# A new home and an earlier place in the queue for the memory's values in a hybrid decoder layer

**Profile.** How to read it: one execution, slowest core, us unless ns; L and a number is a source line. 1 busy time by engine, 2 the same in 40 slices (tenths; PEclk the granted TensorE clock), 3 DMA queues, 4 the chain that set the end, 5 groups by cost and what they waited for, 6 DMA issues and landing times.

```text
span 971.5 us, 16821 instructions; the slowest of 8 cores (964.7 to 971.5 us)
## 1 busy us (share of the span) xinstructions
PE 917.5 (94%) x5152; PEld 448.3 (46%) x5152; DVE 493.6 (51%) x896; ACT 423.1 (44%) x739; POOL 145.0 (15%) x261
## 2 busy tenths in 40 slices
PE   5887999999999879999999999999999999999996
PEld 1444565445445434444444444444444444444444
DVE  4358588587575856677774111332111342222377
ACT  4678978977878645555542111001111001111343
POOL 5033232222322331000020000000000000000000
PEclk9989999999999989999999999999999999999998
DMA  8994398553551684200246221322123221000036
GB/s 165 185 205 130 67 141 233 111 87 100 117 93 38 105 162 83 45 1 1 44 65 110 44 34 32 48 32 36 28 44 45 41 38 20 1 1 1 1 120 228
DMA packets 41555, 74.81 MB, mean 77 GB/s; under 512 B 3968, under 2 KB 9856, under 8 KB 41344
## 3 DMA queue, kind: packets, MB, share of 16 engines
q0 software_dynamic: 25488, 45.79, 30.3%
q1 hardware_dynamic: 15984, 27.96, 8.9%
HBM read 109.41 MB, written 9.44 MB: 122 GB/s over the span
## 4 chain that ended last, share of the span: by engine, by line
PE 80%; DVE 7%; DMA 5%; issue 4%; ACT 2%; SPq 1%; DVEq 0%; ACTq 0%
PE PS L943 31%; PE PS L523 14%; PE PS L469 10%; PE PS L823 5%; PE PS L613 5%; PE PS L913 4%; DMA X<-xT 3%; PE PS L482 2%; DVE H L1353 2%; PE PS L556 1%; DMA XVT<-kvs 1%; DVE X L1803 1%; PE PS L731 1%; DMA T<-pos 1%; PE PS L713 1%
## 5 line engine op out<-in xcount | busy, mean ns | idle before, releaser
L943 PE MATMUL PS<-HTF,W 128*128 128x512 bf16 x1408 | 304.9, 379 | 0.7 <-DVE HTF L1353 0.7
L943 PEld LDWEIGHTS PS<-HTF,W 128*128 128x128 bf16 x1408 | 137.7, 98 | 167.2 <-issue 1.4
L1318 ACT ACTIVATE GS<-PS 128x512 f32<-128x512 f32 x88 | 52.5, 597 | 345.2 <-PE PS L943 345.2
L1774 DVE TENSOR_TENSOR HID<-PS,GS 128x512 bf16<-128x512 f32 x88 | 60.8, 691 | 230.3 <-PE PS L943 229.2
L1824 POOL DMA_DIRECT2D W<-wu x174 | 93.4, 546 | 544.8 <-PE PS L943 186.6
L469 PE MATMUL PS<-H,W 128*128 128x512 bf16 x576 | 137.0, 381 | 9.9 <-DVE H L1353 5.4
L523 PE MATMUL PS<-HID,W 128*128 128x512 bf16 x480 | 103.9, 379 | 0.0
L1440 DVE TENSOR_TENSOR X<-PS,X 128x512 f32<-128x512 f32 x96 | 65.9, 689 | 71.9 <-PE PS L523 59.2
L469 PEld LDWEIGHTS PS<-H,W 128*128 128x128 bf16 x576 | 53.2, 98 | 72.4 <-issue 18.9
L523 PEld LDWEIGHTS PS<-HID,W 128*128 128x128 bf16 x480 | 47.0, 98 | 56.6
L613 PE MATMUL PS<-XO,W 128*128 128x512 bf16 x256 | 59.8, 379 | 0.6 <-DVE XO L1700 0.6
(11 more groups left out here) (151 smaller groups left out, 1059.1 us busy)
## 6 DMA issues: line engine op xcount, KB each, us to landing
W<-wu POOLq DMA_DIRECT2D x158, 256.0 KB, 5.8
X<-xT SPq DMA_DIRECT2D x12, 1024.0 KB, 12.5
yT<-X SPq DMA_DIRECT2D x6, 1024.0 KB, 4.2
W<-wu POOLq DMA_DIRECT2D x16, 224.0 KB, 3.4
X<-xT SPq DMA_DIRECT2D x8, 256.0 KB, 8.0
yT<-X SPq DMA_DIRECT2D x8, 256.0 KB, 2.2
T<-pos SPq DMA_DIRECT2D x4, 256.0 KB, 6.8
MEMX<-memT SPq DMA_DIRECT2D x1, 1024.0 KB, 38.1
```

The costliest lines, as they stand in the source:

```text
L943: mm = pe.matmul(M.PS[pb][:, :], lhsT=w[:, c * 128:(c + 1) * 128], rhs=M.HTF[g][:, c, :], start=c == 0, stop=c == 7)
L1318: act.activation(out=M.GS[pair % 2][:, :], in_=M.PS[pa][:, :], func=AF.Silu).then_inc(*T["act_gate"].tick())
L1774: dve.tensor_tensor(out=M.HID[:, jj, g * G:(g + 1) * G], in0=M.PS[pa + 1][:, :], in1=M.GS[pair % 2][:, :], op=ALU.mult).then_inc(*T["dve_m ...
```

**Starting point.**

- time, median of 3 executions: 971.52 us
- profiled execution: 972.86 us
- its span (slowest core): 971.5 us
- spans of the eight cores: 964.7 to 971.5 us
- PE busy: 917.5 us (94%)
- DVE busy: 493.6 us (51%)
- ACT busy: 423.1 us (44%)
- POOL busy: 145.0 us (15%)
- share of the chain that ended last: PE, DVE, DMA: 80%, 7%, 5%
- transfer of XVT, issue to landing: 10.4 us

**Computes.**

```python
for l in range(DEPTH):
    h = rms_norm(x, norm_mix[l])
    proj = h @ w_in[l]
    ...                                  # sliding-window attention -> att
    ...                                  # gated linear recurrence   -> rec
    x = x + jnp.concatenate([att, rec], axis=-1) @ w_out[l]

    hq = rms_norm(x, norm_xattn[l])
    mn = rms_norm(mem, norm_mem[l])
    xq = (hq @ w_xq[l]).reshape(B, S, X_HEADS, X_HEAD_DIM)
    xk, xv = jnp.split(mn @ w_xkv[l], 2, axis=-1)
    ...
    xs = jnp.einsum('bqhd,bkhd->bhqk', xq, xk).astype(jnp.float32) * (X_HEAD_DIM ** -0.5)
    xp = jax.nn.softmax(xs, axis=-1).astype(xv.dtype)
    xo = jnp.einsum('bhqk,bkhd->bqhd', xp, xv).reshape(B, S, D_MODEL)
    x = x + xo @ w_xo[l]

    hf = rms_norm(x, norm_ffn[l])
    gate, up = jnp.split(hf @ w_gate_up[l], 2, axis=-1)
    x = x + (jax.nn.silu(gate) * up) @ w_down[l]
return rms_norm(x, norm_final)
```

**Modification.** XVT is moved from the region of ATT0 to the first 4096 bytes (per partition) of the recurrence's region, where the tiles TH0 and TH1 lie during the mixers. The transfer of XVT now waits for the last readers of TH0 and TH1: VectorE's and GpSimd's products of items 14 and 15 and ScalarE's logarithm of item 15. Later the tile XO0 of cross-attention lies in the same place, as before. The order of the queue stays.

```diff
-    M.XVT = at("XVT", O_MIX, [128, 8, MEM], BF16)
+    M.XVT = at("XVT", O_HG, [128, 8, MEM], BF16)
...
-    sp.wait_ge(*P.att[0].take("xv", 2))
+    for j in range(2):
+        sp.wait_ge(*P.th[j].take("xv", 14 + j))
+    sp.wait_ge(*T["act_gate"].at(("ln", 15)))
+    sp.wait_ge(*T["pool_gate"].at(15))
     sp.dma_start(out=M.XVT[:, :, :].rearrange("p a b -> p (a b)"), in_=M.kvs[:, 2048:4096]).then_inc(*T["in_xv"].tick(0))
     sp.wait_ge(*T["pe_att"].at(("av", 15)))
     x_load("3", 3, 3, 1)
```

**Forecast.** The prediction took TensorE to set the pace where the change acts, stopped once by XVT's transfer. Idle time -4.4, clock about -1.3 and late weights +1.0 sum to -4.7 us, giving 967.0 us, between 964.5 and 970.5 us.

**Effect.** The kernel needs nearly the same time, 0.49% less.

The kernel with the change takes 966.81 us (median of 6 executions, 966.47 to 967.23 us), against 971.51 us for the kernel before in the same comparison. The ratio is 0.9951, with a 95% interval of 0.9941 to 0.9961: faster by 4.7 us, clear of the noise and far inside 2%. An execution of any kernel here is now and then some per cent longer (1027.87 and 1102.43 us among the six before), and the ratios leave such executions out. The profiled execution took 966.56 us; its spans by core are 961.5 to 965.2 us (before: 964.7 to 971.5 us).

A forecast was written before the change was run, and what follows sets the result against it.

The forecast's parts named there:

- What bounds the stage, and when XVT can go: Where the change acts, TensorE sets the pace, stopped once by XVT's transfer; XVT can go at about 323 us, 20 us earlier.
- The idle time: TensorE's idling until XVT lands at about 353.4 us, with nothing else to do, goes: -4.4 us.
- The lowered clock: First eight matmuls on XVT, slow after the idling, drop from 3.57 to 2.26 us: about -1.3 us.
- Late weights for the output projection: X's last quarter, starting near 327 us beside three weight loads, can make weights needed from about 334 us late: +1.0 us.
- The strongest way to the slower side: Output projection weights late by 5 us or more, with a lowered clock behind the wait: about 974 us; no chance of its own.
- Whether it reaches the end: TensorE is 94% busy over the span, so nearly all of the -4.7 us sum reaches the kernel's end.

**Why the prediction was right.**

The forecast was 967.0 us, between 964.5 and 970.5 us, and the kernel took 966.81 us (ratio to the kernel before 0.9951, 0.9941 to 0.9961). The main cause is that the memory's values XVT are asked for 20 us earlier: TensorE's wait for them, 2.1 to 4.4 us on five cores, is gone, and so is what stood behind it. With XVT early and the last quarter of X left as late as before, the ratio was 0.9947; with XVT in its new home but asked for as late as before it was 1.0006. The sum came out, but its terms were off, in ways that made up for each other.

- **What bounds the stage, and when XVT can go.** The prediction said that TensorE sets the pace, that one transfer stops it, and that XVT could be issued near 323 us, right behind VectorE's last product with TH, and land long before it is needed. It went out 0.18 us behind that product and landed 19.6 us ahead of its use on core 1.
- **The idle time, -4.4 us.** Right for core 1, whose row it was read from: from the first scores to the first matmul on XVT the time fell from 8.51 to 3.90 us, 4.6 us. In the mean of eight cores it was 2.5 us, because three cores waited 0 to 0.8 us for XVT. The row of the slowest core was taken for all of them, but with its wait gone another one is the slowest: in the profiled execution after the change it was core 0, which had waited 0.5 us in the kernel before.
- **The lowered clock, -1.3 us.** The right mechanism, a little too small. TensorE's granted clock fell while it stood idle, and the products behind began at 0.50 of full speed (1.2 GHz). On core 1 the first eight matmuls went from 3.57 to 2.17 us (-1.4 us), and the small products behind them ran slow as well, so that the stretch to the next scores fell from 11.36 to 9.58 us, 1.8 us. That idle time is the cause is shown by the kernel before with 20 useless matmuls put into the wait: no matmul on XVT ran slow on any core, and the ratio was 0.9984 (0.9969 to 0.9999). The Trainium skill (TensorE: Matmul & The Clock Gate, "Part 1: The HAM clock gate") says that the clock is throttled by default and that activity releases it; this trace agrees, with 0.81 granted behind the idle stretch and 1.00 where it was filled.
- **What the prediction did not have.** On the three cores with little wait for XVT, the clock was not the main loss behind it: TensorE waited 2.3 to 2.7 us there for the weights that are multiplied with XVT. XVT's 512 KB and the 1 MB of the last quarter of X, asked for at 342 us, shared the DMA engines with them. The change took both out of that stretch and this wait went too; with XVT early and X still at 341 us, 0.2, 0.3 and 1.3 us of it were left on three cores. So those cores gained as well, by another route.
- **Late weights for the output projection, +1.0 us.** Over-sized. The transfers of 320 to 343 us did fill the DMA engines (share 0.74 to 1.04 on core 1), and waits for weights of 0.45 to 0.96 us appeared on five cores, but a wait for VectorE a little later, 0.7 us before, shrank in exchange to under 0.2 us there. The stretch up to the first scores grew by 0.4 us in the mean of the cores whose clock stayed full on the way (24.8 to 25.2 us). The strongest way to the slower side, weights late by 5 us, did not come about: the longest such wait was 0.96 us.
- **Whether it reaches the end.** Yes: from the scores behind the products on XVT to the end it takes 606.2 us before and 606.3 us after on core 1. The prediction's reason, that TensorE is busy 94% of the span, would not have shown it by itself.

From VectorE's last product with TH to those scores core 1 gained 6.4 us (44.70 to 38.32 us), the mean of the cores 4.2 us, and the time of the kernel, that of its slowest core in each execution, 4.7 us. That the forecast of 4.7 us fits so closely is partly luck: it left out 0.5 us of the low clock and the weights' wait, charged 0.6 us too much for traffic, and took one core for all.

**What to carry to other kernels.**

Where a transfer waits for a buffer to come free, see who last used the bytes it lands in: here a home whose owner is done 20 us earlier took the whole wait away, while moving the other large transfer out of the way did not make this one faster (512 KB took 6 to 10 us beside the weights in both orders). Count with such a wait all that hangs on it: the idle time, the slow matmuls behind it, and the other transfers that the late one pushes back. And read the wait on all cores before sizing it: it was 4.4 us on the slowest core and nothing on another.

**What the runs showed that was not expected.**

Taking the 1 MB transfer of X away from beside XVT did not make XVT land sooner. With X behind it XVT took 6.1 to 10.4 us to land, and with X sent 15 to 16 us ahead, and landed before XVT was asked for, 9.5 to 10.3 us. The earlier X kept the DMA engines busier while the weights were asked for (share 0.89 on core 3 from 320 to 343 us, 0.80 on the same core before). That it pushed the weights back into XVT's time is my reading of this; it was not tested by itself.

The useless matmuls cost little in time, since the wait they stood in was a real one on the slowest cores: the kernel with 20 of them was not slower (0.9984, 0.9969 to 0.9999).
